# First loads of the delta rule in another order and in pieces; eight merge weight tiles loaded during the delta rule

**Profile.** The page is one execution under the profiler, slowest core; times in us unless marked ns, Lnnn a source line. Parts: engine busy times, 40 slices in busy tenths (PEclk is TensorE's granted clock), DMA queues, the critical chain, the costliest instruction groups (busy, mean ns, idle before and its releaser), DMA issues. The chain is left out here.

```text
span 1746.0 us, 26222 instructions; the slowest of 8 cores (1733.6 to 1746.0 us)
## 1 busy us (share of the span) xinstructions
PE 1476.6 (85%) x9996; PEld 1332.2 (76%) x9996; DVE 1092.1 (63%) x2025; ACT 904.4 (52%) x1498; POOL 347.3 (20%) x383
## 2 busy tenths in 40 slices
PE   3489999999599999607989889988988859799997
PEld 1189999999598888406878878878887749588885
DVE  3627777667458888742466556656656536576664
ACT  4415554555468898823455555555555334732222
POOL 0000000000000000003656547456565300000000
PEclk9789999999799999855999999999999979899999
DMA  8244555553422322042300040040000067156673
GB/s 269 79 126 133 158 161 168 155 155 100 134 84 67 89 87 67 13 99 85 115 17 16 11 121 14 10 121 14 16 13 8 1 197 251 70 185 244 247 253 109
DMA packets 70059, 186.00 MB, mean 107 GB/s; under 512 B 12512, under 2 KB 35184, under 8 KB 66736
## 3 DMA queue, kind: packets, MB, share of 16 engines
q1 hardware_dynamic: 59472, 158.00, 29.9%
q10 hardware_dynamic: 10464, 26.33, 4.0%
HBM read 162.72 MB, written 21.58 MB: 106 GB/s over the span
## 5 line engine op out<-in xcount | busy, mean ns | idle before, releaser
L1422 POOL TENSOR_TENSOR d_am<-d_at,d_level 128x512 fp32r<-128x512 f32 (+1 forms) x224 | 256.3, 1161 | 581.3 <-DVE d_at L1655 414.8
L451 PE MATMUL p_ps_d<-u_hi,p_w_hi 128*128 128x396 f32 (+3 forms) x672 | 209.4, 312 | 32.3 <-DVE p_w_lo L323 32.3
L1670 DVE TENSOR_TENSOR d_tt<-d_tt,d_ps_x 128x512 fp32r<-128x512 f32 (+1 forms) x192 | 123.7, 651 | 168.1 <-PE d_ps_x L1523 167.2
L451 PE MATMUL p_ps_d<-u_hi,p_w_lo 128*128 128x396 f32 (+3 forms) x672 | 207.6, 309 | 0.0
L451 PE MATMUL p_ps_d<-u_lo,p_w_hi 128*128 128x396 f32 (+3 forms) x672 | 206.8, 308 | 0.0
L1847 ACT ACTIVATE d_ut<-d_ps_u 128x512 fp32r<-128x512 f32 (+1 forms) x192 | 107.4, 571 | 177.5 <-PE d_ps_u L1528 171.6
L1842 ACT ACTIVATE d_xs<-d_ps_x 128x512 fp32r<-128x512 f32 (+1 forms) x224 | 124.6, 573 | 91.2 <-PE d_ps_x L1514 71.6
L1523 PE MATMUL d_ps_x<-d_xs,d_ut 128*128 128x256 f32 x720 | 122.4, 294 | 38.6 <-ACT d_xs L1842 37.6
L451 PEld LDWEIGHTS p_ps_d<-u_hi,p_w_hi 128*128 128x128 f32 x672 | 127.2, 189 | 32.7 <-DVE p_w_lo L323 32.4
L994 PE MATMUL l_ps_d<-u_hi,l_w_hi 128*128 128x256 f32 (+3 forms) x448 | 141.2, 315 | 12.1 <-DVE l_w_lo L323 12.1
L1523 PEld LDWEIGHTS d_ps_x<-d_xs,d_ut 128*128 128x128 f32 x720 | 100.2, 196 | 52.6 <-ACT d_xs L1842 52.0
(11 more groups left out here) (309 smaller groups left out, 3592.1 us busy)
## 6 DMA issues: line engine op xcount, KB each, us to landing
m_raw<-in_w_up SPq DMA_DIRECT2D x64, 512.0 KB, 4.8
p_raw<-in_w_in SPq DMA_DIRECT2D x32, 512.0 KB, 5.4
p_ada_w<-in_w_ada SPq DMA_DIRECT2D x16, 1024.0 KB, 6.7
l_raw<-in_w_in SPq DMA_DIRECT2D x32, 512.0 KB, 4.7
m_raw<-in_w_down SPq DMA_DIRECT2D x32, 512.0 KB, 6.6
m_raw<-in_w_merge SPq DMA_DIRECT2D x24, 512.0 KB, 13.8
a_ada_w<-in_w_ada SPq DMA_DIRECT2D x8, 1024.0 KB, 15.7
d_rbt<-decay_scratch SPq DMA_DIRECT2D x60, 128.0 KB, 4.0
```

The costliest lines, as they stand in the source:

```text
L451: mm = e.matmul(ps_d[no % 3][:, 0:width], wt[:, slot, k, :], u[:, k, c0:c0 + width], start=(i == 0), stop=(i == 3 * KT - 1))
L1422: e.tensor_tensor(by_two(am[half][:, l % 2], n), by_two(at[half], n), spread(level_mask[:, s:s + n // 2, l, :]), ALU.mult).then_inc(am_ok[ ...
L1670: e.tensor_tensor(tt[half][:, 0:n], tt[half][:, 0:n].bitcast(F32), of4(ps_x[half])[:, 0:n], ALU.add).then_inc(tt_ok[half], 1)
```

**Old kernel.**

| | before |
|---|---|
| time of the profiled execution | 1747.83 us |
| its span on the slowest core (cores 1733.6 to 1746.0) | 1746.0 us |
| PE, PEld busy | 85%, 76% of the span |
| DVE, ACT, POOL busy | 63%, 52%, 20% |
| mean granted TensorE clock, core 0 | 0.941 |
| DMA, mean over the span | 107 GB/s |

**Reference program.**

```python
k_beta = k * beta[..., None]
decay  = exp(where(incl, g[..., :, None] - g[..., None, :], -inf))
lower  = where(strict, einsum('...ik,...jk->...ij', k_beta, k) * decay, 0.0)
t_inv  = triangular_solve(eye + lower, eye)      # per head, direction and chunk
...                                              # serial steps over the chunks
y_dn = rmsnorm(from_dirs(o), onorm) * silu(z)
mix  = (g_dn * (y_dn @ w_branch_dn) + g_lru * (y_lru @ w_branch_lru)) @ w_out
h    = h + gate_rows(rmsnorm(mix), ...)
f_gate, f_val = split(u @ w_up)
f    = gelu(ffn_dwconv(f_gate)) * f_val
h    = h + gate_rows(rmsnorm(f @ w_down), ...)
```

**Patch.** In the delta rule SyncE now loads the context keys of the first pair alone, then round 0's rows, then the rest of the pair. ScalarE's constants go in pieces: the columns of `off` and `level_mask` that round 0 uses first, the others after them, and round 1 waits for those. Eight raw weight tiles are allocated before the delta rule and are loaded by SyncE behind its last rows; the merge finds them there, and its ring of raw buffers is 8 instead of 10. The parameter passing of `WeightSlots`, the removed copy of `load_rows` and the new semaphores' names are left out.

```diff
@@ deltanet @@
-        def load_rows(rnd, half):          # was inside the sync block, now outside it
+        def load_rows(e, rnd, half):
...
         @block.sync
...
-                e.dma_start(kt[:, p % 2], two(sh.k_d)).then_inc(keys_in[p % 2], 16)
+                at = 0 if p else N_CTX
+                e.dma_start(kt[:, p % 2, :, at:], two(sh.k_d)[:, :, at:]).then_inc(keys_in[p % 2], 16)
...
-            for rnd in range(ROUNDS):
+            e.dma_start(kt[:, 0, :, 0:N_CTX], sh.k_d[0:2].rearrange("h p n -> p h n")[:, :, 0:N_CTX]).then_inc(first_keys, 16)
+            load_rows(e, 0, 1)
+            load_rows(e, 0, 0)
+            load_pair(0)
+            for rnd in range(1, ROUNDS):
                 if own(rnd) and pair(rnd) + 1 < PAIRS:
                     load_pair(pair(rnd) + 1)
                 for half in (1, 0):
-                    load_rows(rnd, half)
-                if rnd == 0:
-                    load_pair(0)
+                    load_rows(e, rnd, half)
+            for n in range(MERGE_AHEAD):
+                e.dma_start(sh.merge_raw[:, n], io["w_merge"][n]).then_inc(sh.merge_in[n], 16)
@@ gpsimd @@
                 if l == 0:
+                    if rnd == 1:
+                        e.wait_ge(masks_in, 32)
                     e.wait_ge(at_ok[half], rnd + 1)
...
-            e.wait_ge(masks_in, 32)
+            e.wait_ge(first_masks, 16)
@@ tensor @@
             def keys_by_keys(rnd, half):
-                e.wait_ge(keys_in[parity(rnd)], 16 * (pair(rnd) // 2 + 1))
+                if rnd == 0:
+                    e.wait_ge(first_keys, 16)
+                else:
+                    e.wait_ge(keys_in[parity(rnd)], 16 * (pair(rnd) // 2 + 1))
@@ vector @@
                 e.wait_ge(rb_in[half], rows_loaded(rnd, half))
+                if rnd == 1:
+                    e.wait_ge(off_in, 32)
...
-            e.wait_ge(off_in, 16)
+            e.wait_ge(first_off, 16)
             for half in (1, 0):
                 exponents(0, half)
-            e.wait_ge(masks_in, 32)
@@ scalar @@
-            e.dma_start(off[:], io["off"]).then_inc(off_in, 16)
-            for dst, src in ((level_mask, "level"), (strict, "strict")):
-                e.dma_start(dst[:], io[src]).then_inc(masks_in, 16)
+            e.dma_start(off[:, 2:4], io["off"][:, 2:4]).then_inc(first_off, 16)
+            e.dma_start(level_mask[:, 0:2], io["level"][:, 0:2]).then_inc(first_masks, 16)
+            for lo, hi in ((0, 2), (4, 9)):
+                e.dma_start(off[:, lo:hi], io["off"][:, lo:hi]).then_inc(off_in, 16)
+            e.dma_start(level_mask[:, 2:], io["level"][:, 2:]).then_inc(masks_in, 16)
+            e.dma_start(strict[:], io["strict"]).then_inc(masks_in, 16)
@@ merge_and_ffn @@
-        SPLITS_W, RAW_W, AHEAD = 3, 10, 2
-        w = WeightSlots(nc, sh, ctx, "m", SPLITS_W, RAW_W)
+        SPLITS_W, RAW_W, AHEAD = 3, MERGE_AHEAD, 2        # MERGE_AHEAD = 8
+        w = WeightSlots(nc, sh, ctx, "m", SPLITS_W, RAW_W, (sh.merge_raw, sh.merge_in))
...
-                e.dma_start(w.raw[:, n % RAW_W], source(kind, i)).then_inc(w.loaded[n % RAW_W], 16)
+                if before >= 0:
+                    e.dma_start(w.raw[:, n % RAW_W], source(kind, i)).then_inc(w.loaded[n % RAW_W], 16)
@@ build, ahead of the delta rule @@
+        sh.merge_raw = sb("merge_raw", [P, MERGE_AHEAD, KT, P])
+        sh.merge_in = [nc.alloc_semaphore(f"merge_in{i}") for i in range(MERGE_AHEAD)]
         deltanet(nc, sh, io)
```

More of the change, by code:

```diff
@@ L323, in low_weight, with __init__ @@
     e.tensor_tensor(w.lo[:, slot], w.raw[:, raw], w.hi[:, slot].bitcast(F32), ALU.subtract).then_inc(w.lo_ok[slot], 1)
+MERGE_AHEAD = 8
 class WeightSlots:
-    def __init__(self, nc, sh, ctx, tag, slots, raw_slots):
+    def __init__(self, nc, sh, ctx, tag, slots, raw_slots, raw=None):
         sb = lambda n, of, d: ctx.enter_context(nc.sbuf_tensor(f"{tag}_{n}", [P, of, KT, P], d))
@@ L332, in __init__ @@
         self.slots, self.raw_slots = slots, raw_slots
-        self.raw, self.hi, self.lo = sb("raw", raw_slots, F32), sb("w_hi", slots, F32R), sb("w_lo", slots, F32R)
-        self.loaded, self.hi_ok, self.lo_ok = sems("loaded", raw_slots), sems("hi_ok", slots), sems("lo_ok", slots)
+        self.hi, self.lo = sb("w_hi", slots, F32R), sb("w_lo", slots, F32R)
+        self.hi_ok, self.lo_ok = sems("hi_ok", slots), sems("lo_ok", slots)
+        self.raw, self.loaded = raw or (sb("raw", raw_slots, F32), sems("loaded", raw_slots))
     def load(self, e, n, block):
@@ L1339, in deltanet @@
         wide = lambda x, n: min(x + 2, n)
-        off_in, masks_in = sem("d_off_in"), sem("d_masks_in")
+        off_in, masks_in, first_keys, first_off, first_masks = (
+            sem(f"d_{x}") for x in ("off_in", "masks_in", "first_keys", "first_off", "first_masks"))
         keys_in = [sem(f"d_keys_in{i}") for i in range(2)]
@@ L1371, in rows_loaded @@
             return 16 * sum(len(rows_of(x, half)) for x in range(rnd + 1))
+        def load_rows(e, rnd, half):
+            wait(e, dd_ok[half], rnd)
+            for x, row, n, c0, width in rows_of(rnd, half):
+                src = sh.grow_d[row:row + n, c0:c0 + width]
+                dst = rbt[half][:, x:x + 2]
+                if n == 1:
+                    e.dma_start(dst.rearrange("p c n -> p (c n)"), src.broadcast_to([P, width])).then_inc(rb_in[half], 16)
+                else:
+                    e.dma_start(dst, src.unsqueeze(0).broadcast_to([P, n, width])).then_inc(rb_in[half], 16)
         @block.sync
@@ L1382, in load_pair @@
                     e.dma_start(dst, two(src)).then_inc(pair_in[p % 2], 16)
-            def load_rows(rnd, half):
[L1386 to L1393, removed]
-            for rnd in range(ROUNDS):
+            e.dma_start(kt[:, 0, :, 0:N_CTX], sh.k_d[0:2].rearrange("h p n -> p h n")[:, :, 0:N_CTX]).then_inc(first_keys, 16)
[3 more added lines that the diff above has]
+            for rnd in range(1, ROUNDS):
                 if own(rnd) and pair(rnd) + 1 < PAIRS:
```

**After the run.** Run time went down by 0.67%.

The changed kernel took 0.9933 of the time before, 95% interval 0.9904 to 0.9962. Its profiled execution took 1734.71 us, against 1747.83 us. Measured once more with more rounds it took 0.9940 (0.9924 to 0.9957): 1735.6 against 1746.4 us. Ratios compare executions in which no die had a lowered clock, while the medians over all of them (1803.43 us before, 1769.16 us after) hold such executions of both kernels. I had predicted 1724 us, a saving of 24 us, with a range of 1712 to 1738 us: the direction was right and the time lies in the range, but of the saving only about half came.

The account below looks back on a forecast made before the run. It took the kernel to wait for transfers at the starts of delta rule and merge, with the FFN loop bound by TensorE: 1747.8 - 15 - 9 + 0 = 1724 us, range 1712 to 1738.

Parts of the forecast that it names:

- The start of the delta rule: Delta rule's first masked level: needs 1.3 MB, 9 us at 145 GB/s, so it starts near 777, 15 us earlier.
- nothing of this is given back: Rest of the delta rule: round 0 is one serial chain, later loads land long before use, so the 15 us stay saved.
- The start of the merge: Merge's first product: with eight weight tiles resident only the split, about 3.7 us, stays; 9 us less.
- nothing else would idle TensorE: Start of the merge: of 12.6 us TensorE idle time, only the split (about 3.7 us with y's own copy) stays.
- The FFN: FFN loop with two buffers fewer: gate tile requested 4.6 us later still lands in time; cost 0 to 2 us.
- The strongest way to slower: FFN: later tiles take 8 us to land, costing 1.2 us in each of 32 steps, 37 us in all: 1761 us.

**Why the prediction was half right: 24 us forecast, 12 measured.**

**The main cause.** The change is worth 0.67% (0.9933, interval 0.9904 to 0.9962) because the delta rule's first masked level starts 7.0 us earlier and the merge's first stage is 8.1 us shorter, means of eight cores in one execution of each kernel. With the new first loads alone the kernel took 0.9983 (0.9967 to 0.9999) of the time before, with the eight weight tiles alone 0.9969 (0.9955 to 0.9982). The 7.0 us are good to about 2 us: the kernel with the eight tiles alone starts the delta rule with the same loads as the kernel before, and its first level came after 24.3 us, not 26.4; against it the new first loads alone gave 5.7 us. The shortfall lies in the start of the delta rule, where I had counted 15 us, and in the slowest core, which gained less than the mean.

**The start of the delta rule: the term was mis-sized, 15 us for 7.0.** I reasoned that the first level then needs 1.3 MB, and that these take 9 us at 145 GB/s. The failed step is that these 1.3 MB would have the queues to themselves. They did not: the rest of the pair followed at once on SyncE's queue, and on ScalarE's queue the other masks stood behind the first ones and moved beside the rows. On the slowest core the window from the first load to the landing of the last rows shows what was moved:

```profile
764.30:784.50 20.20, 1.22 (x4) 0.93 (x4) 1.84 (x5) 1.91 (x2) 0.00 (x0) 0.50 0.78 179
```

20.2 us at 179 GB/s are 3.6 MB, not 1.3. ScalarE's queue moved 2.19 MB of them and SyncE's 1.43; with all that round 0 does not need held back, the two moved 0.59 and 0.75 MB until the rows had landed. The keys did come early (4.3 us after the first load instead of 23.7, means), but the rows, which had been first in their queue before too, were in hand after 11.7 instead of 12.1 us for the first half and after 17.1 instead of 19.4 us for the second. I had read the wait for the keys as the limit and not asked what the next one was. With everything that round 0 does not need held back until the rows had landed, all rows were in hand after 9.0 us, with 134 GB/s and 1.34 MB in 10 us on core 0, and the first level came after 12.4 us instead of 19.4; the kernel took 0.9893 (0.9877 to 0.9908). So the 9 us were right for a case that the change did not make. The saving against the kernel before is then 13.9 us at this place, close to the 15 forecast.

The Trainium skill, DMA: Bandwidth & Descriptors, section "Queues, rings and completion order", states that each DMA engine goes round between the queues that have work for it, a packet at a time. The trace agrees in kind: on the slowest core the second half's rows stood within the first 0.75 MB of their own queue, and 3.6 MB had been moved when they were in hand, 2.19 MB of it on the other queue. Which of the two queues' later loads delayed them more was not tested.

**A second wait hid behind the first, in VectorE's order of work.** VectorE forms the decays of both halves before the first half's A, so A, and the first level, wait for the second half's rows: `d_at` at 785.59 on the slowest core, its own rows in hand at 777.69. The prediction did not see this, though the kernel before shows both waits, here on core 0:

```profile
777.18 1.14 DVE L1643 SCALAR_TENSOR_TENSOR d_dec<-d_rbt,gcol,d_off 128x128 f32<-128x128 f32 x4 [12.97 <-DMA d_rbt<-decay_scratch]
...
784.34 1.14 DVE L1643 SCALAR_TENSOR_TENSOR d_dec<-d_rbt,gcol,d_off 128x128 f32<-128x128 f32 x4 [6.02 <-DMA d_rbt<-decay_scratch]
```

In the changed kernel the first level follows the second of these groups by 2.3 us. By that the level of the kernel before could have started near 786.6 with its keys in hand, 5 us before 791.82 and not 15 (an estimate from these rows), as long as the second half's rows came no sooner.

With the second half's decay moved behind the first half's A, and the loads as they are, the first level came after 14.4 us instead of 19.4, and the kernel took 0.9910 (0.9894 to 0.9925). This and the held-back loads are two ways to the same wait, so their gains must not be added; the two together were not run.

**That nothing of this is given back in the rest of the delta rule: right.** From the first level to the merge 614.3 us before and 613.8 after. The rest of the keys, the other masks and round 1's rows held up nothing.

**The start of the merge: nearly right, 9 us for 8.1.** The first product starts 3.6 us after the phase, as forecast (3.7). That nothing else would idle TensorE was wrong on one core of each pair: ScalarE waited for the 1 MB of y_lru, which landed 11.6 us after its issue on the slowest core, before it would split the third weight tile, and TensorE stood 1.7 to 2.8 us on these four cores.

```profile
1413.02 1.06 ACT L2024 ACTIVATE m_w_hi<-merge_raw 128x1024 fp32r<-128x1024 f32 x1 [7.53 <-DMA m_yl<-y_lru_scratch]
...
1415.39 0.39 PE L2080 MATMUL m_ps_v<-m_yd,m_w_hi 128*128 128x256 f32 x1 [2.48 <-DVE m_w_lo L2029]
```

With y_lru taken up four jobs later the stage lasted 101.4 instead of 103.5 us in the mean and at most 102.1 instead of 106.5, and the kernel took 0.9907 (0.9892 to 0.9921), beside 0.9940 (0.9924 to 0.9957) for the change as it is.

**The FFN: right, 0 us.** The gate tile is requested later and ScalarE waits 122.0 us for such tiles instead of 61.1, but the part from the first gate product to the end takes 224.8 us against 224.7. The strongest way to slower (tiles that take 8 us) did not occur: on the slowest core the tiles of the gate and value products landed 4.4 us after their issue, in the median. The ring of eight with the old first loads has 224.6 us.

**The slowest core.** The sum of the terms was taken for the time of the kernel, which is that of the slowest core. The mean span fell by 15.0 us and the slowest by 13.1 in the profiled runs, 12.6 and 10.8 in the longer measurement. One core of each pair gets its first loads later than the other: the first level came 20.9 to 22.5 us after the first load on cores 0, 2, 5 and 7, and 16.3 to 17.5 on the others. Before, the stretch was 24.6 to 28.6 us.

**What to carry to other kernels.**

Loads that are put ahead can land hardly sooner while the rest follows at once on the same and on the other queue: here the keys at the head came after 4.3 us, but the rows right behind them gained 0.4 and 2.3 us. Count the bytes in flight up to the landing, not those needed, and hold the rest back with a wait if the head start is to be had. Before a wait is priced, look for the wait right behind it, also in an engine's fixed order of work: an instruction for the other half, placed ahead, makes both halves wait for the later data. And where the metric is the slowest core, read the stretch on the slow core of a pair, where the saving was smaller here. Last, look how far a stretch moves that nothing changed, 2 us in this start, before a small difference in it is read.

**What the runs showed of the hardware.**

The two cores of a pair got very different rates from the same program in the first 14 us of the delta rule. The changed kernel, core 0 and core 1, each from its first load:

```profile
763.10:777.10 14.00, 1.22 (x4) 0.93 (x4) 0.89 (x2) 1.28 (x1) 0.00 (x0) 0.50 0.72 125
```

```profile
760.10:774.10 14.00, 1.22 (x4) 0.93 (x4) 1.86 (x6) 1.91 (x2) 0.00 (x0) 0.50 0.80 244
```

125 and 244 GB/s, and in all four pairs the core that started earlier by its own clock had the shorter stretch. The Trainium skill, HBM Reference, section "Specifications (TRN2)", states that the two cores of a domain share about 716 GB/s. As means over 14 us the two windows come to 369 GB/s, about half of that, so the total does not explain the gap by itself; whether it binds in shorter stretches was not looked at, and the cause was not tested.

An idle time of 2.5 us on TensorE in the merge was followed by a window of 4 us with a granted clock of 0.62, between the levels of 1.2 and 2.4 GHz; without the idle time the clock rose to 1.00 and stayed there up to 1461 us. At the start of the delta rule the clock stayed at half for a time that differs from core to core. Windows of 4 us in the kernel before, first core 0:

```profile
820.00:824.00 4.00, 4.00 (x27) 3.84 (x26) 2.42 (x6) 1.68 (x3) 1.16 (x1) 0.78 0.01 4
...
828.00:832.00 4.00, 2.48 (x18) 2.03 (x16) 3.25 (x6) 1.79 (x3) 2.64 (x3) 1.00 0.00 0
832.00:836.00 4.00, 3.95 (x17) 3.82 (x17) 0.87 (x2) 1.19 (x2) 3.44 (x3) 0.50 0.00 0
```

and core 2:

```profile
804.00:808.00 4.00, 3.31 (x20) 3.12 (x20) 1.57 (x6) 1.20 (x2) 1.07 (x1) 0.75 0.00 0
```

The first level ran at 791.8 and 787.8 us. Up to 820 on core 0, and up to 804 on core 2, the granted clock was 0.50. If these windows hold half and then full clock, it rose near 822 and 806, 30 and 18 us after the first level. Core 2 then had 1.00 in every window up to 848. Core 0 fell back to half for 832 to 836, behind a window in which TensorE was busy 2.48 of 4 us and stood at most 0.7 us at a time. The stretch from first level to merge was 617.3 us on core 0 and 610.3 on core 2; how much of that the clock makes was not separated. This spread of 7 us is as large as the effects studied here, and is why they are read as means over cores.
